# Positions loaded to every row, four buffers for the latents' squares, and roundings of weight chunks moved at the ends of stages

## The diff under test

No product of the network changes; one small product of PE goes, and the rest is order, buffers and where the positions' rows come from.

1. The first feed of `prenorm` moves ahead, between the sixth and the seventh square; the second moves between the fifth and the sixth rounding of AHI.
2. In `residual`, stages 2 and 6, the feed moves from ahead of all squares to behind the fifth (stage 6 has no chunk left to round, before and after). In stages 4 and 5, and in `shift_norm` of stage 1, the fourth feed moves from behind the eighth square to behind the seventh. The feed in the next stage's norm moves from behind block 3 to behind block 5.
3. In `mixer1` the positions are loaded as 128 equal rows; PE's product with ones goes, and DVE converts and multiplies from SBUF instead of from PSUM. The tiles of the angles move to other addresses.
4. In `mixer1` one of the two feeds behind the sines moves behind the squares, all five squares come directly behind the other, in four buffers, and one table load in advance stands ahead of them; both inverse roots stand behind them. PE sums the three squares of c_q, does the first VB product, sums the two squares of c_kv, and does the second VB product. Both sums use bank 6 and VB banks 7 and 5.

```diff
@@ prenorm
                 act.activation(SQ[:, d % 2], X[:, d], ACT.Square).then_inc(*sq.up(s, d))
+                if first and d == 5:
+                    feed()
 ...
-            if first:
-                feed()
             for d in range(DB):
 ...
-            if first:
-                feed()
+                if first and d == 4:
+                    feed()
@@ residual
-            if r not in (1, 4, 5):
-                feed()
 ...
-                if r in (1, 4, 5) and j % 2 == 1:
+                if j in (1, 3, 5, 6) if r in (4, 5) else j == 4:
                     feed()
 ...
-                if d == 3:
+                if d == 5:
                     feed()
@@ shift_norm
-                if j % 2 if r == 1 else j == 4:
+                if j in (1, 3, 5, 6) if r == 1 else j == 4:
                     feed()
@@ mixer1
-        SQM = sb("SQM", [P, 2, S], F32, R + 84)
-        POSI, POSF = sb("POSI", [1, S], I32, R + 107), sb("POSF", [1, S], F32, R + 109)
+        SQM = sb("SQM", [P, 4, S], F32, R + 84)
+        POSI, POSF = sb("POSI", [P, S], I32, R + 20), sb("POSF", [P, S], F32, R + 22)
 ...
-            pe.wait_ge(*angle("pos"))
-            pe.matmul(PS[:, 7], ONES[0:1, :], POSF[:, :], start=True, stop=True).then_inc(*pos_mm.up())
 ...
+            def sum_latent(g):
+                for _, b in LORA[3 * g:3 * g + 3]:
+                    pe.wait_ge(*lora_sq(b))
+                    pe.matmul(PS[:, 6], ONES[:, :], SQM[:, b % 4], start=b in (0, 3), stop=b in (2, 4)) \
+                        .then_inc(*lora_sum.up(b))
+
+            sum_latent(0)
             n, slot = take()
+            project_vb(0, slot, 7)
+            pe.wait_ge(*lora_ln(0))
+            sum_latent(1)
             pe.wait_ge(*misc())
-            project_vb(0, slot, 5)
-            pe.wait_ge(*lora_ln(0))
-            project_vb(1, slot, 6)
+            project_vb(1, slot, 5)
 ...
-            act.dma_start(POSI[:, :], io["positions"]).then_inc(*in_pos.up(by=16))
+            act.dma_start(POSI[:, :], io["positions"].to_broadcast([P, S])).then_inc(*in_pos.up("value", by=16))
 ...
             feed()
+            act.preload_act_table_set("natural_log_exp_and_others")
 ...
+            for b in range(5):
+                act.wait_ge(*first_mm(b))
+                if b == 4:
+                    act.wait_ge(*lora_sum(0))
+                act.activation(SQM[:, b % 4], PS[:, b], ACT.Square).then_inc(*lora_sq.up(b))
             feed()
             act.wait_ge(*first_mm(5))
             act.activation(MISC[:, :], PS[:, 5], ACT.Copy).then_inc(*misc.up())
 ...
+            for g in range(2):
+                root(g)
 ...
-            dve.wait_ge(*in_pick())
-            dve.wait_ge(*pos_mm())
+            dve.wait_ge(*angle("pos"))
             for j in range(2):
-                dve.tensor_scalar(ANG[:, :], PS[:, 7], INV[:, j:j + 1], None, ALU.mult).then_inc(*angle.up(j))
+                dve.tensor_scalar(ANG[:, :], POSF[:, :], INV[:, j:j + 1], None, ALU.mult).then_inc(*angle.up(j))
```

More of the change, by code:

```diff
@@ L989, in mixer1 @@
         KRT = sb("KRT", [P, S], F32, R + 105)
-        SQM = sb("SQM", [P, 2, S], F32, R + 84)
-        POSI, POSF = sb("POSI", [1, S], I32, R + 107), sb("POSF", [1, S], F32, R + 109)
-        ANG, TURNS = sb("ANG", [P, S], F32, R + 111), sb("TURNS", [P, S], I32, R + 113)
-        TURNF, REST = sb("TURNF", [P, S], F32, R + 115), sb("REST", [P, 2, S], F32, R + 99)
+        SQM = sb("SQM", [P, 4, S], F32, R + 84)
+        POSI, POSF = sb("POSI", [P, S], I32, R + 20), sb("POSF", [P, S], F32, R + 22)
+        ANG, TURNS = sb("ANG", [P, S], F32, R + 24), sb("TURNS", [P, S], I32, R + 26)
+        TURNF, REST = sb("TURNF", [P, S], F32, R + 28), sb("REST", [P, 2, S], F32, R + 30)
         ROT32, ROT64, PICK_KI, ROT_KI, PICK_KR, ROT_KR = (PICK[:, j] for j in range(6))
@@ L1036, in rotate @@
             dve.tensor_tensor(out, T1[rows, :], T2[rows, :], ALU.add).then_inc(*rot_out.up(key))
-        VT = [sb("VT0", [P, S], F32, R + 89), sb("VT1", [P, S], F32, R + 91)] + 4 * [RIN]
+        VT = [sb("VT0", [P, S], F32, R + 34), sb("VT1", [P, S], F32, R + 36)] + 4 * [RIN]
         def by_token(x):
@@ L1073, in on_pe @@
             freed[n], freed[m] = first_mm(1), first_mm(3)
-            pe.wait_ge(*angle("pos"))
-            pe.matmul(PS[:, 7], ONES[0:1, :], POSF[:, :], start=True, stop=True).then_inc(*pos_mm.up())
             n, slot = take()
-            for f in range(2):
-                linear(PS[:, 4 + f], slot, f * P, 2 * P, A).then_inc(*first_mm.up(4 + f))
+            linear(PS[:, 4], slot, 0, 2 * P, A).then_inc(*first_mm.up(4))
+            linear(PS[:, 5], slot, P, 2 * P, A).then_inc(*first_mm.up(5))
             freed[n] = first_mm(5)
[L1080 to L1085, removed]
+            def sum_latent(g):
[4 more added lines that the diff above has]
+            sum_latent(0)
             n, slot = take()
+            project_vb(0, slot, 7)
+            pe.wait_ge(*lora_ln(0))
+            sum_latent(1)
             pe.wait_ge(*misc())
-            project_vb(0, slot, 5)
-            pe.wait_ge(*lora_ln(0))
-            project_vb(1, slot, 6)
+            project_vb(1, slot, 5)
             freed[n] = vb_mm(1)
-            turn_vb(0, 5)
-            turn_vb(1, 6)
+            turn_vb(0, 7)
+            turn_vb(1, 5)
             n, slot = take()
@@ L1107, in on_pe @@
             pe.matmul(PS[:, 4], PICK_KI, MISC[:, :], start=True, stop=True)
-            pe.wait_ge(*vb_copy(0))
+            pe.wait_ge(*vb_copy(1))
             rotated("ki", 5, ROT_KI, MISC[:, :])
-            pe.wait_ge(*vb_copy(1))
+            pe.wait_ge(*lora_ln(1))
             pe.matmul(PS[:, 6], PICK_KR, MISC[:, :], start=True, stop=True)
-            pe.wait_ge(*lora_ln(1))
             rotated("kr", 7, ROT_KR, MISC[:, :])
@@ L1155, in on_act @@
             act.wait_ge(*a_lo(1, DB - 1, 1))
-            act.dma_start(POSI[:, :], io["positions"]).then_inc(*in_pos.up(by=16))
-            for dst, name in ((INV, "inv"), (ROTQ, "rot_q")):
+            act.dma_start(POSI[:, :], io["positions"].to_broadcast([P, S])).then_inc(*in_pos.up("value", by=16))
+            for dst, name, ev in ((INV, "inv", in_pos.up(by=16)), (ROTQ, "rot_q", in_pick.up("rot_q", by=16))):
                 c = CONST_AT[name]
-                act.dma_start(dst[:, :], io["consts"][:, c:c + dst.shape[-1]]).then_inc(*in_pick.up(name, by=16))
+                act.dma_start(dst[:, :], io["consts"][:, c:c + dst.shape[-1]]).then_inc(*ev)
             for j, name in enumerate(("rot32", "rot64", "pick_ki", "rot_ki", "pick_kr", "rot_kr")):
@@ L1171, in on_act, with root @@
             feed()
+            act.preload_act_table_set("natural_log_exp_and_others")
+            def root(g):
+                out = (RIN, RIN2)[g]
+                act.wait_ge(*lora_sum(2 + 2 * g))
+                act.activation(out[:, :], PS[:, 6], ACT.Ln, bias=EPSC[:, 0:1], scale=1.0 / (Q_LORA, KV_LORA)[g]) \
+                    .then_inc(*lora_ln.up(g))
+                act.wait_ge(*lora_ln(g))
+                act.activation(out[:, :], out[:, :], ACT.Exp, scale=-0.5).then_inc(*lora_rin.up(g))
+            for b in range(5):
[3 more added lines that the diff above has]
+                act.activation(SQM[:, b % 4], PS[:, b], ACT.Square).then_inc(*lora_sq.up(b))
             feed()
@@ L1191, in on_act @@
                 if b in (1, 2):
-                    copy_vt(b - 1, 4 + b)
+                    copy_vt(b - 1, 9 - 2 * b)
                 elif b > 2:
-                    copy_vb(b - 3, 2 + b)
+                    copy_vb(b - 3, 13 - 2 * b)
             feed()
```

## The program it belongs to

```python
proj = u @ w_in                                  # latents c_q (384), c_kv (256), k_rope, k_idx, w_idx, qkv_b, gates
c_q, c_kv = rms_norm(c_q, g_cq), rms_norm(c_kv, g_ckv)
...
inv = ROPE_THETA ** (-arange(half) / half)       # rope(x, pos), for half = 16 and half = 32
ang = pos.astype(float32)[..., None] * inv
cos, sin = cos(ang), sin(ang)
```

```python
h = rms_norm(x, g_pre) * (1 + scale) + shift
x = x + 0.5 * gate * rms_norm(swiglu(h, w_gate, w_up, w_down), g_post)
```

## Where the time went without the edit

| what | value |
|---|---|
| median of three runs | 3096.6 us (3096.38 to 3100.65) |
| profiled execution, its own time | 3101.03 us |
| its span | 3099.6 us, so 1.4 us lie outside of it |
| PE busy | 2948.3 us, 95% of the span |
| DVE, ACT, POOL busy | 1140.8, 1068.0 and 1241.4 us (37%, 34%, 40%) |
| mean granted TensorE clock | 0.975 of full speed |
| chain of work that ended last | PE 89%, DVE 5%, ACT 3%, issue 1%, POOL 1%, DMA 1% |
| HBM | 93 GB/s over the span |

### Profiler output for the unedited kernel

One profiled execution on the slowest core, in us unless ns is written; L12 is line 12 of the kernel. 1 busy time (PEld: TensorE's weight loads), 2 busy tenths in 40 slices (PEclk: granted clock), 3 DMA queues, 4 the chain that ended last, 5 costly groups with the idle time before them and its releaser, 6 DMA issues.

```text
span 3099.6 us, 33386 instructions
## 1 busy us (share of the span) xinstructions
PE 2948.3 (95%) x13722; PEld 2383.8 (77%) x13722; DVE 1140.8 (37%) x2052; ACT 1068.0 (34%) x1432; POOL 1241.4 (40%) x932
## 2 busy tenths in 40 slices
PE   7999997999999899998999989999989989899998
PEld 5888876666788788876888768888868867678886
DVE  6344125874224411004221166666641141242201
ACT  2222234335334422223222344444432243332222
POOL 2444431332234344543444423434424435444442
PEclk9999998899999999998999999999999999999999
DMA  5455221111112122221222212212112312212221
GB/s 234 183 193 213 103 82 61 55 68 55 62 43 95 68 95 96 99 103 56 99 104 97 95 52 82 82 69 82 69 55 95 109 71 107 82 68 97 102 101 68
DMA packets 41706, 290.51 MB, mean 94 GB/s; under 512 B 4561, under 2 KB 6865, under 8 KB 9426
## 3 DMA queue, kind: packets, MB, share of 16 engines
q1 hardware_dynamic: 36320, 257.17, 23.2%
q10 hardware_dynamic: 5234, 31.20, 2.5%
HBM read 286.26 MB, written 2.10 MB: 93 GB/s over the span
## 4 chain that ended last, share of the span: by engine, by line
PE 89%; DVE 5%; ACT 3%; issue 1%; POOL 1%; DMA 1%; SPq 0%; DVEq 0%; ACTq 0%
PE PS L208 25%; PE PS L210 25%; PE PS L209 25%; PE PS L1863 2%; POOL WLO L194 1%; ACT WHI L181 1%; PE PS L631 1%; PE PS L1650 1%; PE PS L2444 1%; PE PS L1879 1%; PE PS L575 1%; PE PS L1123 1%; PE PS L1416 1%; PE PS L1902 1%; PE PS L1622 1%
## 5 line engine op out<-in xcount | busy, mean ns | idle before, releaser
L194 POOL TENSOR_TENSOR WLO<-RAW,WHI 128x512 fp32r<-128x512 f32 x928 | 1241.2, 1369 | 1820.6 <-ACT WHI L181 1820.5
L208 PE MATMUL PS<-AHI,WHI 128*128 128x512 f32 (+1 forms) x2472 | 976.4, 395 | 40.5 <-DVE ALO L364 18.5
L210 PE MATMUL PS<-AHI,WLO 128*128 128x512 f32 (+1 forms) x2472 | 949.2, 384 | 0.0
L209 PE MATMUL PS<-ALO,WHI 128*128 128x512 f32 (+1 forms) x2472 | 949.0, 384 | 0.0
L181 ACT ACTIVATE WHI<-RAW 128x2048 fp32r<-128x2048 f32 x232 | 443.6, 1912 | 511.9 <-DMA RAW<-in_weights 489.7
L208 PEld LDWEIGHTS PS<-AHI,WHI 128*128 128x128 f32 x2472 | 469.1, 190 | 152.1 <-issue 35.3
L209 PEld LDWEIGHTS PS<-ALO,WHI 128*128 128x128 f32 x2472 | 469.7, 190 | 92.9 <-issue 7.0
L210 PEld LDWEIGHTS PS<-AHI,WLO 128*128 128x128 f32 x2472 | 468.8, 190 | 92.7
L208 PE MATMUL PS<-HHI,WHI 128*128 128x512 f32 x704 | 274.0, 389 | 0.3 <-DVE MOD L639 0.3
L210 PE MATMUL PS<-HHI,WLO 128*128 128x512 f32 x704 | 273.9, 389 | 0.0
L209 PE MATMUL PS<-HLO,WHI 128*128 128x512 f32 x704 | 273.9, 389 | 0.0
(11 more groups left out here) (419 smaller groups left out, 3477.5 us busy)
## 6 DMA issues: line engine op xcount, KB each, us to landing
RAW<-in_weights SPq DMA_DIRECT2D x232, 1024.0 KB, 4.8
MW<-in_w_mod ACTq DMA_DIRECT2D x10, 2560.0 KB, 10.0
MWF<-in_w_mod SPq DMA_DIRECT2D x8, 1024.0 KB, 14.8
MW<-in_w_mod SPq DMA_DIRECT2D x1, 2560.0 KB, 27.9
X<-in_xT SPq DMA_DIRECT2D x1, 2048.0 KB, 14.5
out_xT<-X ACTq DMA_DIRECT2D x8, 256.0 KB, 2.0
MEMT<-in_memT ACTq DMA_DIRECT2D x1, 1024.0 KB, 7.0
MASKB<-in_consts ACTq DMA_DIRECT2D x1, 576.0 KB, 3.7
```

The costliest lines, as they stand in the source:

```text
L194: m = pool.tensor_tensor(WLO[:, n % SLOTS, cols], RAW[:, n % SLOTS, cols], WHI[:, n % SLOTS, cols].bitcast(F32), ALU.subtract)
L208: pe.matmul(out, WHI[:, slot, cols], hi, start=first, stop=False)
L209: pe.matmul(out, WHI[:, slot, cols], lo, start=False, stop=False)
L210: return pe.matmul(out, WLO[:, slot, cols], hi, start=False, stop=last)
```

## Forecast, written ahead of the run

PE was taken to bound the kernel (95% busy), with time won only where it waits or runs slowly. 4.6 + 11.4 + 3.8 + 4.6 + 4.4 + 3.6 = 32.4 us, from 3096.6 to 3064, range 3054 to 3077.

## On the chip

The edit saved 0.99% of the run time.

The changed kernel took 3070.87 us (median, 3065.95 to 3071.65), the kernel before 3098.62 beside it. The ratio of the two is 0.9901, with a 95% interval of 0.9890 to 0.9913, so 27 to 34 us less. The profiled execution is 30.2 us shorter: span 3069.4 instead of 3099.6. Forecast were 32.4 less and a time of 3064 (3054 to 3077); of the 6.9 between that and the measured median, 2.0 lie in the kernel before, whose median was 3096.6 when the forecast was made.

What follows compares the result with a forecast made beforehand.

Steps and rivals of the forecast that it cites:

- First norm: Start of the first FFN: PE starts 5.3 us earlier, part goes back; 4.6 us saved (3 to 5.5).
- the 2 us of waiting that I put beside the second rounding: First norm: POOL disturbs DVE's last three blocks, so PE waits there for perhaps 2 us.
- First mixer: Angles start 8.9 us earlier, PE's first wait shrinks, the second goes; 11.4 us saved (ends 8 and 17).
- The loss of 3.5 beside POOL: First mixer: DVE's angle operations, slowed while POOL makes the third chunk's low part, lose 3.5 us.
- rival (a): First mixer: angles undisturbed by POOL, wait too short for the clock to drop; 6 us more saved, 3058; chance 0.13.
- Ends of stages 1, 4, 5: Rounding one square earlier shortens PE's waits at these stage ends; 3.8, 4.4 and 3.6 us saved.
- Rival (b): Stages 1, 4, 5: DVE's x parts or a late load hold PE; 2 of 11.8 us remain, 3074; chance 0.13.
- End of stage 2: Feed behind the fifth square: wait ahead of L294 falls to 2.6, sums at full clock; 4.6 us saved (2.7 to 5).
- the two sums behind a wait of 2.6 keep the clock: End of stage 2: PE's two sums run at the full clock, taking 1.9 us less in all.
- (c): First mixer: replicated positions load split into single numbers, 54 us, lands late; 3118, slower; chance 0.04.
- (d): Moved feeds wait for loads everywhere, something else holds the angles; within 6 us of before; chance 0.03.
- the one costed at nothing: Next stage's norm: moving the feed from behind block 3 to behind block 5 costs nothing.

Runs made afterwards that it cites:

- angles_feed: Changed kernel with the first mixer's third chunk rounded ahead of the constants' seven loads that ACT issues; ratio 0.9909 to the kernel before.
- gate_feed: Changed kernel with one feed of stage 3's gated sum moved from behind the first sigmoid to ahead of the norm's root; 3058.37 us, ratio 0.9867 to the kernel before.
- all_ahead: Changed kernel with three feeds moved ahead: stage 2's third chunk, the gated sum's, the first mixer's third chunk; 3057.21 us, ratio 0.9857 to the kernel before.
- first_norm: Kernel before with only the first norm's two feeds at their new places; ratio 0.9973.
- latents: Kernel before with only the new order of the latents' work in the first mixer, PE's position product kept; ratio 0.9966.

## Afterwards

### Why the prediction was right, and by how much it wasn't

- **First norm** (4.6): 4.17 behind the root, 5.8 alone. The feed's place and the releaser came as forecast. PE's first product came 5.1 behind the root instead of 9.55, 4.4 earlier where I had 5.3: DVE's T didn't follow the root, which ended at 40.75, but began at 42.08, behind the modulation's coefficients (COEF). Against that, the 2 us of waiting that I put beside the second rounding were one wait of 0.15. The difference between the two traces is half-clock stretches in the FFN (10.2 us against 6.8).
- **First mixer** (11.4): 11.16, for the reasons given. PE's wait was 5.72 (5.3 forecast), there was no second one, the third chunk was waited for 1.52 (1), and the angles came within 0.6 at either end. The loss of 3.5 beside POOL was 3.45. One reading was loose: in the earlier trace rows the clock's mean of 0.87 puts its fall at 506.7, 3.8 us into the wait and not 3.1. That is still inside the forecast wait of 5.3, so only rival (a), which wanted a wait too short for the fall, is touched. On the rule named there (the Trainium skill, SBUF — State Buffer, Who interferes with whom: who issues first holds the shared ports for the whole instruction, and the other is blocked) the rows agree in part. The operation that began just ahead of POOL, at 479.39, took its usual 0.69, and those that began beside a piece of POOL's lasted about as long as a piece (1.40 to 1.67), not the whole chunk. But by these rows the engines weren't kept apart for whole instructions: a piece takes 1.26 alone (5.03 / 4) and an operation 0.43, 1.69 together, and in `angles_feed` an operation began every 1.43 (472.48, 473.91, 475.34).
- **Ends of stages 1, 4, 5** (3.8, 4.4, 3.6): 3.89, 5.12, 3.52. At stage 4 no wait is left, and at stage 5 one of 5.76. Rival (b) is out: no other wait stepped in there.
- **End of stage 2** (4.6): 2.85. The wait shrank as forecast, 5.33 to 2.58; "the two sums behind a wait of 2.6 keep the clock" is the step that failed. They ran at half clock, but for their first half microsecond at most, here and in all eight traces with that edit:

```profile
1375.00:1376.00 1.00, 1.00 (x3) 0.35 (x2) 0.00 (x0) 0.00 (x0) 1.00 (x2) 0.50 0.88 369
```

I took one place (stage 0, 2.58, full clock) for a rule. The trace of the kernel before spoke against it: at the end of stage 3 PE waits 2.58 too, until 1778.50, and a microsecond and a half later its clock is at half:

```profile
1780.00:1781.00 1.00, 0.87 (x3) 0.15 (x1) 0.41 (x2) 0.62 (x3) 0.69 (x1) 0.50 0.09 33
```

The changed kernel's own end of stage 0 shows the same wait of 2.58 with the half clock behind it, which is the −1.08 of the table.
- **Between the places** I forecast nothing; it was −3.8 in all. The clearest loss is in the memory (1.70): the 3.44 wait with its half clock went (5.12), and behind the 2.85 wait, unchanged in length, the clock now falls. Before, then after:

```profile
2546.00:2547.00 1.00, 1.00 (x6) 0.88 (x5) 0.00 (x0) 0.98 (x2) 0.32 (x1) 1.00 0.10 41
```

```profile
2518.00:2519.00 1.00, 1.00 (x3) 0.76 (x3) 0.00 (x0) 0.98 (x2) 0.79 (x1) 0.50 0.00 0
```

It fell there in six of the eight traces with the stage ends moved and in none of the five without. What decides is open: `gate_feed` and `all_ahead` have the same wait and the full clock.
- **The start**: 3.3 of the 30.2 came ahead of the root, and no edit accounts for them. Without them 26.9 stand against 32.4; the missing 5.5 are 3.8 between the places and 1.7 at them, which is the end of stage 2. That 30.2 comes so near to 32.4 is in part luck.
- **Rivals (a), (c), (d)**: the angles were disturbed. The positions landed 2.9 us after their load was issued, not some 54; what DVE's conversion at 476.76 waited for last was the load of the inverse frequencies behind it, 3.2 instead of 1.7. Every edit did something but the one costed at nothing.

### What to carry to other kernels

A wait of a tuned kernel is best read from the engine waited for: here most came from a rounding that stood in ACT's queue ahead of something urgent, while ACT had idled shortly before. Price such a move by the wait that remains. Do not count the half clock that goes with a wait as won until the next wait has been read too: 1.6 to 1.7 us came back twice at a wait 20 to 30 us further on. Compare two traces from an instruction behind their common start.

### What was not expected of the hardware

- PE's four products on squares speed up from 3.76 to 1.96 us, the first fast four beginning anywhere between 28.42 and 40.73, and the whole kernel shifts with it: the root lay between 36.54 and 42.73. The granted clock reads 1.00 on both sides of it (24 to 40 us, in the kernel before, `first_norm` and `latents`), so that column doesn't show what sped up.
- Beside POOL's subtraction a DVE operation with one SBUF input (0.43 alone) took 1.40 to 1.48 where it began with one of POOL's pieces, and one with two inputs (0.69 alone) 1.67.
- Behind the same wait of 1.96 the clock fell from 1.00 to 0.50 in the traces with the edit of stage 1 and not in those without it. Nor does every fall stand behind a wait: in the kernel before it was at 0.50 from 159 to 162 us, with PE busy all through 154 to 163, little more than a microsecond behind 2.3 us of products of a single column (L631).
